# Which half of the partitions holds which picks: even and odd ranks of every head, not four heads each

**Profile.** The page is one execution under the profiler, slowest core; times in us unless marked ns, Lnnn a source line. Parts: engine busy times, 40 slices in busy tenths (PEclk is TensorE's granted clock), DMA queues, the critical chain, the costliest instruction groups (busy, mean ns, idle before and its releaser), DMA issues.

```text
span 849.5 us, 5796 instructions; the slowest of 8 cores (837.6 to 849.5 us)
## 1 busy us (share of the span) xinstructions
PE 606.5 (71%) x2352; PEld 207.1 (24%) x2352; DVE 218.8 (26%) x393; ACT 62.2 (7%) x155; POOL 127.4 (15%) x132
## 2 busy tenths in 40 slices
PE   2867688999997767676577767777654565757767
PEld 0222243344421222121122222222111121212222
DVE  1000010102000000000100001066558575478781
ACT  0110010012000000010000001011001101001110
POOL 0000000000000000000000000002336564466631
PEclk9899977788878899998989999999987786889989
DMA  9999999999999999999999999999999999889962
GB/s 272 327 335 336 343 342 345 343 346 343 342 343 343 341 342 341 343 344 338 342 343 344 343 345 339 347 345 334 349 336 324 335 344 344 265 258 320 346 222 90
DMA packets 33450, 276.50 MB, mean 325 GB/s; under 512 B 11746, under 2 KB 12002, under 8 KB 12266
## 3 DMA queue, kind: packets, MB, share of 16 engines
q1 hardware_dynamic: 14992, 207.63, 71.7%
q0 software_dynamic: 18432, 68.51, 23.9%
HBM read 341.32 MB, written 0.52 MB: 402 GB/s over the span
## 4 chain that ended last, share of the span: by engine, by line
DMA 74%; PE 19%; issue 4%; DVE 1%; POOL 1%; SPq 0%; ACT 0%; POOLq 0%; DVEq 0%
DMA slot_pair<-stream 54%; PE bank L365 11%; DMA slot_pair<-up,up_rows 8%; DMA home_keys<-down,expert 4%; PE bank L440 4%; DMA home_h2t<-down,expert 4%; PE bank L626 4%; DMA home_mod<-down,expert 3%; DMA slot_pair<-down,expert 2%; DVE products_b L1003 1%; POOL slot_pair L348 0%; POOL slot_pair L336 0%; PE h_rows L475 0%; PE h_rows L615 0%; PE h_rows L462 0%
## 5 line engine op out<-in xcount | busy, mean ns | idle before, releaser
L365 PE MATMUL bank<-slot_pair,cond_rep 128*64 128x512 f32 x768 | 210.2, 697 | 109.5 <-DMA slot_pair<-stream 109.4
L626 PE MATMUL bank<-slot_pair,diag 128*64 128x512 f32 x512 | 135.1, 689 | 74.9 <-DMA slot_pair<-up,up_rows 60.6
L365 PE MATMUL bank<-slot_pair,h_t 128*64 128x512 f32 x448 | 120.3, 695 | 21.1 <-DMA slot_pair<-stream 20.0
L365 PEld LDWEIGHTS bank<-slot_pair,cond_rep 128*64 128x64 f32 x768 | 59.6, 157 | 252.1 <-issue 127.7
L336 POOL DMA_INDIRECT home_xr<-down,expert x6 | 6.1, 1012 | 577.5 <-DVE expert L977 576.2
L626 PEld LDWEIGHTS bank<-slot_pair,diag 128*64 128x64 f32 x512 | 45.9, 158 | 164.4 <-issue 163.0
L348 POOL DMA_INDIRECT slot_pair<-up,up_rows x64 | 63.3, 988 | 98.5 <-PE bank L626 41.7
L365 PEld LDWEIGHTS bank<-slot_pair,h_t 128*64 128x64 f32 x448 | 36.0, 156 | 100.3 <-issue 76.8
L799 DVE TENSOR_TENSOR small<-h_rows,vec 128x8 f32<-128x8 f32 x8 | 1.0, 166 | 174.2 <-PE h_rows L384 174.2
L365 PE MATMUL bank<-slot_pair,m_t 128*64 128x512 f32 x128 | 34.2, 683 | 13.7 <-DMA slot_pair<-stream 12.9
L440 PE MATMUL bank<-slot_pair,h_t 128*128 128x512 f32 x64 | 33.9, 701 | 0.3 <-DMA slot_pair<-stream 0.3
(11 more groups left out here) (174 smaller groups left out, 339.3 us busy)
## 6 DMA issues: line engine op xcount, KB each, us to landing
slot_pair<-stream SPq DMA_DIRECT2D x97, 2048.0 KB, 32.8
xr<-x_rows SPq DMA_DIRECT2D x1, 1024.0 KB, 14.7
pool_wt<-pool_w SPq DMA_DIRECT2D x1, 1024.0 KB, 36.3
keys<-keys_t SPq DMA_DIRECT2D x1, 1024.0 KB, 35.7
slot_pair<-up,up_rows POOLq DMA_INDIRECT x64
vec<-vec_in SPq DMA_DIRECT2D x1, 488.5 KB, 6.0
slot_pair<-down,expert POOLq DMA_INDIRECT x22
out<-x SPq DMA_DIRECT2D x1, 256.0 KB, 2.1
```

Source lines behind the costliest of these rows:

```text
L365: mm = pe.matmul(bank[b][h * T:(h + 1) * T, :], lhs(cc), w[:, c, h, :], start=(cc == 0 and not opened), stop=(cc == 2 * count - 1))
L626: mm = pe.matmul(bank[g][h * T:(h + 1) * T, :], diag[n // PER % DIAGS][:, n % PER, :], rows[:, h * BANK:(h + 1) * BANK], start=(n == 0), s ...
```

**Old kernel.**

| what | number |
|---|---|
| time, median of 3 runs | 849.8 us (847.29 to 851.82) |
| time of the profiled execution; span of its slowest core (core 7) | 851.34 us; 849.5 us |
| spans of the 8 cores | 837.6 to 849.5 us |
| busy share: PE, DVE, POOL, ACT | 71%, 26%, 15%, 7% |
| the weight stream (queue q1) | 207.63 MB, 14,992 packets |
| the gathers (queue q0) | 68.51 MB, 18,432 packets |
| the chain that ended last | DMA 74%, PE 19%, issue 4%, DVE 1% |
| gathers issued | 64 of down, 64 of up |

**Computes.**

```python
top, pos = lax.top_k(cand, PEER_TOPK)          # per token and head: 16 picks, best first
idx = jnp.take_along_axis(cidx, pos, axis=-1)
gate = jax.nn.softmax(top, axis=-1)

def block(args):
    hb, ib, gb = args
    u = expert_down[ib]
    a = jnp.einsum('td,thkd->thk', hb, u)
    act = jax.nn.gelu(a, approximate=False) * gb
    vv = expert_up[ib]
    return jnp.einsum('thk,thkd->td', act, vv)
```

**Change tried.** A head's 16 ranks are split between the two partitions of the token: the lower one holds ranks 0, 2, 4, ..., 14, the upper one ranks 1, 3, ..., 15. A head has eight columns (`SLOTS`) and the columns run through all eight heads. `expert_f`, `no_row`, `down_f` and the new `pick_weight` take that layout; the top-16 search stays as it was, with its heads in halves, and two steps that were one instruction each become four instructions over 64 partitions (`halves`), some of which read one half of the partitions and write the other. The number of columns, of gathers and of rows is the same.

```diff
+SLOTS = TOPK // 2
 def picks_of(g):
-    return slice(g // 4 * TOPK + g % 4, (g // 4 + 1) * TOPK, 4)
+    return slice(g // 2 * SLOTS + g % 2, (g // 2 + 1) * SLOTS, 2)
 def column(n):
-    return n // TOPK * TOPK + n // PER % 4 + n % PER * 4
+    return n // SLOTS * SLOTS + n // PER % 2 + n % PER * 2
...
-        expert_f = at("expert_f", [P, 4, TOPK], o + 41 * KB)
-        no_row = at("no_row", [P, 2, TOPK], o + 37 * KB + 640)
-        down_f = at("down_f", [P, 2, TOPK], o + 35 * KB + 768)
+        expert_f = at("expert_f", [P, 2 * 4, SLOTS], o + 41 * KB)
+        no_row = at("no_row", [P, 4, SLOTS], o + 37 * KB + 640)
+        down_f = at("down_f", [P, 4, SLOTS], o + 35 * KB + 768)
+        pick_weight = at("pick_weight", [P, 2 * 4, SLOTS], o + 41 * KB + 640)
...
-                    step(dve.scalar_tensor_tensor(out=expert_f[:, 2 * b:2 * b + 2, :], in0=key_ij[:, :, 0, :], scalar=float(NK),
-                                                  in1=key_ij[:, :, 1, :], op0=ALU.mult, op1=ALU.add))
+                    def halves(own, of):
+                        for half in range(2):
+                            heads = slice(4 * b + 2 * half, 4 * b + 2 * half + 2)
+                            held = slice(half * T, (half + 1) * T)
+                            for taker in range(2):
+                                ins = own(of[taker * T:(taker + 1) * T, heads, :], held, slice(taker, TOPK, 2))
+                        return ins
+                    step(halves(lambda out, held, ranks: dve.scalar_tensor_tensor(
+                        out=out, in0=key_ij[held, :, 0, ranks], scalar=float(NK),
+                        in1=key_ij[held, :, 1, ranks], op0=ALU.mult, op1=ALU.add), expert_f))
...
-                    step(dve.scalar_tensor_tensor(out=w, in0=w, scalar=SMALLEST_NORMAL, in1=w, op0=ALU.is_ge, op1=ALU.mult))
-                    step(dve.tensor_scalar(no_row[:, :, :], w, 0.0, float(N_EXPERTS), ALU.is_equal, ALU.mult))
-                    step(dve.tensor_tensor(down_f[:, :, :], expert_f[:, two, :], no_row[:, :, :], ALU.add))
+                    step(halves(lambda out, held, ranks: dve.scalar_tensor_tensor(
+                        out=out, in0=weight[held, two, ranks], scalar=SMALLEST_NORMAL,
+                        in1=weight[held, two, ranks], op0=ALU.is_ge, op1=ALU.mult), pick_weight))
+                    step(dve.tensor_scalar(no_row[:, :, :], pick_weight[:, four, :], 0.0, float(N_EXPERTS),
+                                           ALU.is_equal, ALU.mult))
+                    step(dve.tensor_tensor(down_f[:, :, :], expert_f[:, four, :], no_row[:, :, :], ALU.add))
...
-                weights = weight[:, :, :].rearrange("p h k -> p (h k)")
+                weights = pick_weight[:, :, :].rearrange("p h k -> p (h k)")
```

More of the change, by code:

```diff
@@ L965, in choose @@
                                            picked[:, :, :, :].rearrange("p j k m -> p (j k) m"), AX.X, ALU.add))
-                    step(dve.scalar_tensor_tensor(out=expert_f[:, 2 * b:2 * b + 2, :], in0=key_ij[:, :, 0, :], scalar=float(NK),
-                                                  in1=key_ij[:, :, 1, :], op0=ALU.mult, op1=ALU.add))
+                    def halves(own, of):
[8 more added lines that the diff above has]
+                        in1=key_ij[held, :, 1, ranks], op0=ALU.mult, op1=ALU.add), expert_f))
                     dve.wait_ge(top_exp, b + 1)
-                    two = slice(2 * b, 2 * b + 2)
+                    two, four = slice(2 * b, 2 * b + 2), slice(4 * b, 4 * b + 4)
                     step(dve.tensor_reduce(w_sum[:, two], w, AX.X, ALU.add))
```

**Predicted.** The prediction took the gathers to bound the kernel where the change acts: 849.8 us less 4.8 us of a DMA dip, nothing counted for added VectorE work, gives 845.0 us, between 836 and 854 us.

**After the run.** Faster: a run takes 0.7% less time than it did.

The changed kernel took 843.55 us (median of 7 runs, 841.05 to 846.67), the kernel before 850.8 us beside it (847.29 to 851.92). The ratio is 0.993, with a 95% interval of 0.9912 to 0.9947: 0.7% faster.

The account below looks back on a forecast made before the run.

Parts of the forecast that it names:

- a more even spread of the wanted rows over the partitions: In the gathers: a partition sees eight ranks of all eight heads, not 16 of four, averaging more; 4.8 us less.
- The gathers bound this part of the kernel: Late stretch where the change acts: DMA engines 0.99 busy at 342 GB/s from 780 to 800 us; no byte removed.
- The added VectorE work, 1.1 us per half, costs nothing: Search: six short instructions more per half, at most 0.19 us each, hidden before gathers VectorE awaits 5.55 us anyway.
- Somewhat over half of an 8.5 us dip in the DMA rate of the slowest core goes, 4.8 us: Core 7's gathers: dip to 273 and 266 GB/s lacks 2.9 MB against 342 GB/s; if uneven partitions cause it, 4.8 us goes.
- The strongest way to slower: Gathers: lower half's engines carry 52% of 68.51 MB, 4% longer, 8 us, 858 us; slower by over 0.5%: chance 0.20.
- If rows are dealt without regard to the half, nothing changes: Gathers: rows dealt to engines regardless of half, time stays at 849 us; within 0.5%: chance 0.34.

**Why the prediction was right.**

The forecast was 845.0 us by a more even spread of the wanted rows over the partitions; the time was 843.55 us. The main cause of the outcome is that spread. A gather leaves out rows. With four heads per partition, a token whose four heads keep many or few picks makes its partition heavy or light; with ranks split instead, every partition sees all eight heads. Counted from the inputs, the standard deviation of the wanted rows over the 128 partitions of a core falls from 16.1 to 11.8. Three runs tie the time to it:

- When no row was left out, the two layouts took 1033.33 and 1032.75 us: no gain without left-out rows.
- When the ranks were split unevenly instead (0 to 7 below, 8 to 15 above; standard deviation 25.7 rows), the same rows took 872.08 us, 1.5% more than the kernel before on the same chip (860.15 us), and from 640 to 800 us the DMA engines of core 2 were 0.85 busy where they were 0.96 with the even split.
- When the columns were put back into nearly the old order in time and only the split over partitions was kept, the ratio was 0.9938 (0.9911 to 0.9964), where the change itself has 0.993.

Point by point:

- *The gathers bound this part of the kernel.* Right. The bytes stayed (67.21 MB on core 2, 68.51 on core 7), and the last gather on the chain of the slowest core (core 7 before, core 2 after) landed at 814.62 instead of 822.88 us; TensorE's last stretch behind it stayed, 21.67 after 21.29 us.
- *The added VectorE work, 1.1 us per half, costs nothing.* Right in size (two steps from 0.19 to 0.72 us, 1.06 us per half) and in effect: VectorE still waits 5.89 us for the third gather after it, and with all rows fetched the layout that has the added instructions was not slower.
- *Somewhat over half of an 8.5 us dip in the DMA rate of the slowest core goes, 4.8 us.* The mechanism was right, the term too small and read from too short a stretch: 850.8 to 843.55 us is 7.25 us. The prediction gave no reason for the share, so that the size came this near is partly luck. From 720 to 760 us core 7 ran at 321 and 293 GB/s where it had run at 273 and 266: 75 of the missing 145 GB/s came back, 4.4 us at 342 GB/s. But 780 to 800 us lost 41 GB/s, 2.4 us, so the unevenness was not all in the dip. From 640 to 800 us that core got about four columns further than before, and its span fell by 12.1 us. The kernel got less because its time is that of whichever core is slowest: in the profiled execution core 2, which won nothing, and over the seven runs five different cores.
- *The strongest way to slower: the lower half carries 52% of the rows, and the time is 858 us.* The premise came true, the price didn't. Counted from the inputs the lower half carries 51.6 to 52.0% on every core. But the time fell. An explanation that fits, not a shown one, is that the heaviest single engine counts and not the half: with the dealing of partitions in fours described below it went from 594.6 to 576.2 rows in the mean over the cores. Swapping parity for half of the heads, which evens the halves, took 0.9901 of the kernel before (0.9867 to 0.9935) against 0.993 for the change: too close to say what the surplus costs.
- *If rows are dealt without regard to the half, nothing changes.* The uneven split at 872.08 us rules that out.

Which engine has which partition is not in the trace. With partitions dealt in fours within each half (4k to 4k+3 and 32+4k to 35+4k), the change of the heaviest engine's rows per core correlates with the change of that core's span at 0.84, from one execution of each kernel; with eight consecutive partitions at 0.20. In medians over about ten executions of the split in nearly the old order of columns it is 0.68 against 0.19, and with the parity swapped for half of the heads 0.81 against -0.05. The Trainium skill's page DMA: Bandwidth & Descriptors, section The descriptor swizzle, states just this dealing for a plain transfer to 128 partitions. The runs agree by those 0.68 to 0.84 over eight cores, for gathers with indices; it is an inference, not a record.

What stays open is the price of a row too many. Before to after, 18.4 rows fewer on the heaviest engine went with 6.7 us in the mean over the cores (0.36 us a row) in one execution of each; the same split in nearly the old order of columns took 3.8 us off the mean in 10 executions against 13 (0.20 us a row). With ranks 0 to 7 below and 8 to 15 above the heaviest engine had 150 rows more than in the changed kernel (726.5 against 576.2 in the mean), and the kernel took 872.08 us where, on the same chip, the changed split with nearly the old order of columns took 853.72: 18.4 us, 0.12 us a row. The heaviest engine's count over the whole stage orders the kernels rightly as far as they could be told apart (with eight consecutive partitions per engine the order is the same), but is no formula for the time.

**What to carry to other kernels.**

Where a gather leaves rows out, count the rows per partition, not only in all: in this kernel every consumer waits for all 128 partitions of a gather, and with the same rows the uneven split took 18 us more than the even one. Put things whose counts go together (here the ranks of one head of one token) on different partitions; here it cost 1.06 us of VectorE in each half of the search and no bytes. To see whether such a spread is the cause, fetch everything once in both layouts: a gain that is due to left-out rows must vanish. Then make the spread more uneven with the same rows, as the split by ranks 0 to 7 and 8 to 15 did: a kernel that fetches everything can hide other gains as well.

**What the runs showed of the hardware.**

The packet records of the software queue show two things that I had not reckoned with. A left-out row still leaves a packet, of 4 bytes, that takes 9 ns: core 0 has 7,968 packets of 8 KB and 10,464 of 4 bytes, which are the other 8,416 of its 16,384 rows and 16 for each of 128 gathers. And a row of 8 KB has no fixed price: its packet takes 307 ns at the least, 309 ns in the median, and 381 ns in the mean on core 0 of the changed kernel; with all rows fetched 386 ns, with the uneven split, where engines stand idle, 360 ns. The rate shows the same: with all rows fetched 336 GB/s at 0.99 busy, with the uneven split 301 GB/s at 0.85 busy; that is 354 GB/s per fully busy set of engines (301 / 0.85) against 339 (336 / 0.99). So where some engines idle, the rows of the others are faster, for a reason that the traces do not give. This is a part of why an unevenness of 150 rows cost 18 us and not the 57 us of 150 rows at 0.383 us, but not the larger part: 726.5 rows at 360 ns against 576.2 at 381 ns, an estimate from these means, would still be 42 us.
